# Last stage: the first expert's rows added on GpSimd, the stores on ScalarE's queue, the norm's factors behind the first rows

## The diff under test

GpSimd waits for the rows and adds the first expert's to `x1`; VectorE waits for that add and adds the second's. The stores are issued by ScalarE, the one of tile t-1 behind the root of tile t. SyncE loads the factors behind the rows of tile 0, and VectorE waits for them after its first add.

```diff
@@ -2401,11 +2401,17 @@
         out = sb("y_out", [P, 2, D])
         stat = sb("f_stat", [P, 3, NTT])
 
+        def store(eng, t):
+            n = min(P, NT - t * P)
+            eng.wait_ge(out_ready, t + 1)
+            eng.dma_start(a["y"][t * P:t * P + n, :], out[0:n, t % 2]).then_inc(stored[t % 2], 16)
+
         @block.sync
         def _(sp):
-            sp.dma_start(gain[:], a["norm_final"].to_broadcast([P, D])).then_inc(gain_loaded, 16)
             for t in range(NTT):
                 n = min(P, NT - t * P)
+                if t == 1:
+                    sp.dma_start(gain[:], a["norm_final"].to_broadcast([P, D])).then_inc(gain_loaded, 16)
                 if t >= NBUF:
                     sp.wait_ge(sum2, t - NBUF + 1)
                 sp.dma_start(y2[0:n, t % NBUF, :], e.y2_d.rearrange("(t j) d -> t (j d)", j=2)[t * P:t * P + n, :]).then_inc(loaded[t % NBUF], 16)
@@ -2414,10 +2420,8 @@
         def _(pool):
             for t in range(NTT):
                 n = min(P, NT - t * P)
-                pool.wait_ge(out_ready, t + 1)
-                pool.dma_start(a["y"][t * P:t * P + n, :], out[0:n, t % 2]).then_inc(stored[t % 2], 16)
-            for b in range(2):
-                pool.wait_ge(stored[b], 16 * ((NTT + 1 - b) // 2))
+                pool.wait_ge(loaded[t % NBUF], 16 * (t // NBUF + 1))
+                pool.tensor_tensor(e.x1[0:n, t], e.x1[0:n, t], y2[0:n, t % NBUF, 0:D], ALU.add).then_inc(sum1, 1)
 
         @block.scalar
         def _(act):
@@ -2428,19 +2432,21 @@
                 act.wait_ge(sq, t + 1)
                 act.activation(stat[0:n, 1, t:t + 1], stat[0:n, 0, t:t + 1], ACT.Sqrt, scale=1.0 / D,
                                bias=e.eps[0:n, 0:1]).then_inc(std, 1)
+                if t:
+                    store(act, t - 1)
+            store(act, NTT - 1)
+            for b in range(2):
+                act.wait_ge(stored[b], 16 * ((NTT + 1 - b) // 2))
 
         @block.vector
         def _(dve):
-            dve.wait_ge(gain_loaded, 16)
-
             def add(t):
                 n = min(P, NT - t * P)
-                dve.wait_ge(loaded[t % NBUF], 16 * (t // NBUF + 1))
-                dve.tensor_tensor(e.x1[0:n, t], e.x1[0:n, t], y2[0:n, t % NBUF, 0:D], ALU.add).then_inc(sum1, 1)
                 dve.wait_ge(sum1, t + 1)
                 dve.tensor_tensor(e.x1[0:n, t], e.x1[0:n, t], y2[0:n, t % NBUF, D:], ALU.add).then_inc(sum2, 1)
 
             add(0)
+            dve.wait_ge(gain_loaded, 16)
             for t in range(NTT):
                 n = min(P, NT - t * P)
                 if t + 1 < NTT:
```

## What the kernel has to compute

```python
def rmsnorm(x, g):
    x32 = x.astype(jnp.float32)
    y = x32 * lax.rsqrt(jnp.mean(x32 * x32, axis=-1, keepdims=True) + NORM_EPS)
    return (y * g).astype(x.dtype)
...
x = x + hier_moe(rmsnorm(x, norm_ffn), ...)   # two experts per token, their weighted rows are added
...
y_prompt = rmsnorm(xp, norm_final)            # 1024 tokens of 1024 values
y_sample = rmsnorm(xs, norm_final)            # 32 tokens
```

## Baseline

| what | value |
|---|---|
| time, median of 3 runs | 2001.43 us |
| profiled execution, its own time | 1997.73 us |
| its span | 1996.1 us |
| last stage, from its first load issue to the end | 1948.8 to 1996.1 us |
| VectorE busy in 1949.0 to 1996.1 us | 33.7 us |
| ScalarE busy there | 14.2 us |
| GpSimd busy there (issuing stores) | 4.9 us |
| bytes moved, 1953 to 1973 us | 420 to 424 GB/s |

### One profiled run, no edit

The page is one execution under the profiler, slowest core; times in us unless marked ns, Lnnn a source line. Parts: engine busy times, 40 slices in busy tenths (PEclk is TensorE's granted clock), DMA queues, the critical chain, the costliest instruction groups (busy, mean ns, idle before and its releaser), DMA issues. The chain is left out here.

```text
span 1996.1 us, 35205 instructions
## 1 busy us (share of the span) xinstructions
PE 1761.8 (88%) x15042; PEld 1048.7 (53%) x15042; DVE 761.3 (38%) x1549; ACT 395.8 (20%) x829; POOL 218.9 (11%) x216
## 2 busy tenths in 40 slices
PE   6999889989999699999999999698599819999980
PEld 4654455558788567676666666343455403333320
DVE  4112465522555723333333333379322411111116
ACT  3011344422333111111111111111000102111112
POOL 3000567510000000000000000000000131111100
PEclk9999999989999899999999999799599859999995
DMA  5602899850000001011111010821330047999946
GB/s 194 219 1 73 304 347 379 312 203 33 22 32 32 33 28 41 28 46 34 38 37 45 30 41 16 307 82 55 122 152 32 32 165 303 404 396 407 401 171 271
DMA packets 86460, 292.78 MB, mean 147 GB/s; under 512 B 18312, under 2 KB 28168, under 8 KB 75776
## 3 DMA queue, kind: packets, MB, share of 16 engines
q1 hardware_dynamic: 65712, 228.72, 30.3%
q0 software_dynamic: 19280, 56.49, 7.6%
q10 hardware_dynamic: 1312, 5.31, 0.8%
HBM read 254.44 MB, written 43.90 MB: 149 GB/s over the span
## 5 line engine op out<-in xcount | busy, mean ns | idle before, releaser
L1292 PE MATMUL gate_p<-rows,gate_w 128*128 128x352 f32 x768 | 284.2, 489 | 0.4 <-DMA gate_w<-in_w_in 0.4
L1046 PE MATMUL rw_pp<-rows,rw_w 128*128 128x264 f32 x896 | 205.0, 390 | 8.1 <-DMA rw_w<-in_w_in 8.1
L1046 PEld LDWEIGHTS rw_pp<-rows,rw_w 128*128 128x128 f32 x896 | 171.1, 192 | 40.4 <-DMA rw_w<-in_w_in 8.4
L1292 PEld LDWEIGHTS gate_p<-rows,gate_w 128*128 128x128 f32 x768 | 129.6, 190 | 54.3 <-issue 4.0
L1884 PE MATMUL x_p<-late 128*128 128x512 f32 (+1 forms) x288 | 128.8, 602 | 1.5 <-PEq L1607 1.5
L2153 PE MATMUL moe_gu<-wgu,rows 128*32 128x512 f32 (+1 forms) x640 | 124.3, 613 | 1.6 <-ACT rows L2171 1.2
L2153 PE MATMUL moe_gu<-late,rows 128*32 128x512 f32 (+1 forms) x640 | 122.6, 599 | 0.0
L1518 DVE TENSOR_TENSOR tl<-tl,scan_zb 128x256 f32<-128x256 f32 x64 | 26.9, 421 | 195.7 <-PE scan_zb L1306 195.7
L1661 POOL MEMSET empty<- 128x1056 int32 x1 | 1.0, 977 | 845.8 <-POOLq L1203 845.8
L1884 PEld LDWEIGHTS x_p<-late 128*128 128x128 f32 (+1 forms) x288 | 51.7, 184 | 66.4 <-issue 66.4
L1450 ACT COPY ys<-scan_yp 128x256 f32<-128x256 f32 x80 | 29.8, 372 | 226.4 <-PE scan_yp L1306 226.4
(11 more groups left out here) (384 smaller groups left out, 2948.4 us busy)
## 6 DMA issues: line engine op xcount, KB each, us to landing
wgu<-in_we_gu SPq DMA_DIRECT2D x16, 2048.0 KB, 13.6
late<-in_we_gu SPq DMA_DIRECT2D x16, 2048.0 KB, 12.4
wd<-in_we_down SPq DMA_DIRECT2D x16, 1024.0 KB, 9.5
late<-in_we_down SPq DMA_DIRECT2D x16, 1024.0 KB, 13.5
rows<-in_cache_v SPq DMA_DIRECT2D x44, 256.0 KB, 3.7
gate_rows<-u_rw SPq DMA_DIRECT2D x60, 176.0 KB, 1.8
rows<-in_cache_kT SPq DMA_DIRECT2D x34, 256.0 KB, 5.5
mix_gate<-gate_rows SPq DMA_DIRECT2D x16, 528.0 KB, 3.7
```

What stands on the lines that cost most here:

```text
L1046: mm = pe.matmul(pp[u % 2][:, c, 0:QN], w[:, n % 2, k, :], e.xnT[:, k, at:at + QN], start=(i == 0), stop=(i == KD - 1))
L1292: mm = pe.matmul(out[:, 0:GATE_N], gw[:, j % 2, k, :], e.xnT[:, k, at], start=(k == 0), stop=(k == KD - 1))
```

## On the chip

New time over old: 1.0019, so close to no change.

The changed kernel takes 2005.84 us (median of 33 runs) against 2001.43 us (33 runs). The ratio is 1.0019, with a 95% interval of 1.0012 to 1.0026: slower by 3.8 us, 2.4 to 5.2 (the ratio compares the runs with one another and is not quite the quotient of the two medians). The profiled execution has a span of 1998.5 us against 1996.1 us. All kernels here differ in the last stage alone, and the stages before it end some microseconds apart from one execution to the next, so the stage is also read by itself, from the issue of its first load to the end of the span. It has three stretches: up to the first add, from there to the end of the last product, and the last store.

What follows compares the result with a forecast made beforehand. VectorE paces the last stage; with GpSimd taking turns, rows at 1954.6 plus 20.7, 9.8 and 9.6 us reach 1994.7, and a tail of 8.0 ends the span near 2002.7, 6.6 us longer: 2008 us predicted, 1994 to 2014.

Steps and rivals of the forecast that it cites:

- The step that the two engines hold each other up, by taking turns: Last stage: GpSimd's adds and VectorE's instructions taken to alternate, so a tile costs the GpSimd add plus 1.23 plus 1.29 us.
- The row that it was read from: Span's start: a VectorE TENSOR_SCALAR took 1.54 us under GpSimd's 3.46 us float pass; the same form later took 0.76 us.
- The cost of a tile, 4.8 us: Last stage: GpSimd add of 2.3 us, middle of 1.22 and 3.46, plus 1.23 and 1.29; 1 us more than now.
- The order within the sum: Last stage: nine GpSimd adds, eight VectorE adds, seven or eight products until the last GpSimd add ends, 1994.7; then 8.0 us.
- The factors' load, taken as 1.3 us gained at the start: Last stage's start: 0.5 MB of factors at 420 GB/s no longer precede the first rows, which land at 1954.6, not 1955.9.
- The tail, taken as about unchanged by the stores' new queue: Last stage's end: 8.0 us from the last first-expert add to the end of the span, about as before.
- The sum: Rows at 1954.6, then 20.7, 9.8 and 9.6 us, tail 8.0: span ends near 2002.7, 6.6 us longer; about 2008 us.
- within 0.2%: Whole kernel's time: the outcome of a change within 0.2%, given chance 0.2, beside faster 0.22 and slower 0.58.
- The rival, 1994 us with the adds overlapping: Last stage: adds overlap VectorE at about 2.3 us each; 13 MB of loads and stores end it near 1989; faster 0.22.

## Looking back

### Why the prediction was right on the direction, and which of its terms were off

**The main cause.** The change is slower because GpSimd's adds and VectorE's add and product, all of which read two inputs from SBUF, exclude each other while they run. Where they met, VectorE's add took 3.36 us instead of 1.22 and its product 3.18 us instead of 1.28. Counted one after the other, nine GpSimd adds (two at 2.34 us, seven at about 2.1) and VectorE's nine adds and nine products at their old lengths make 42.0 us, an estimate, of the 42.9 us from the first add to the last product. Four runs bear it out. With both adds back on VectorE, and the rest of the change kept, the kernel took 2000.64 us (ratio to before 0.9993, 0.9982 to 1.0003) against 2005.84 us for the whole change (1.0019, 1.0012 to 1.0026), and the last stage 46.0 us against 50.3. With nine GpSimd adds on tiles of their own, which nothing waits for, added to that kernel, it took 2013.5 us. With memsets in their place, which read nothing, it took 2001.2 us, with all VectorE instructions at their old length. And with the factors in PSUM, under the GpSimd adds of the change, the product was back at 1.28 us and the kernel at 1999.79 us. The Trainium skill, page "SBUF — State Buffer", section "Who interferes with whom", says that a VectorE instruction with two SBUF inputs contends with a GpSimd one that reads SBUF and not with one that only writes. The adds at 3.36 us and the memsets at no cost agree with both halves.

The turns do not make up the whole 6.4 us by which the stretch from the first add to the last product grew. With both adds back on VectorE it was still 2.5 us longer than before the change; the adds on GpSimd account for the other 4.0 us.

**The step that the two engines hold each other up, by taking turns.** Right for the last stage, where it showed wherever a VectorE instruction came up behind a GpSimd add. The row that it was read from was thin ground: near the span's start one VectorE instruction took 1.54 instead of 0.76 us under a GpSimd pass, but it has one SBUF input, and in the last stage a product with one SBUF input ran beside GpSimd's adds at its old 1.28 us. The VectorE add right behind the early instruction has two SBUF inputs and took its usual 1.25 us (20.70 to 21.95 us) while the pass went on until 21.96. So that place does not show the turns of the last stage. What held up the early instruction was not tested, and that the step came true was in part luck.

**The cost of a tile, 4.8 us: a GpSimd add of 2.3 us, then VectorE's add and product.** Nearly right as a sum, with some luck: 2.3 us was only the middle between two bounds, 1.22 and 3.46 us. It is what an add takes with VectorE idle (2.34 us); in the turns it takes about 2.1 us (3.36 less 1.22), and seven of the nine adds were of that kind. The forecast implied 44.4 us between the first add and the end of the last product (from 1954.6 to 2002.7 less the last store's 3.7); measured were 42.9 us, against 36.4 before. The Trainium skill, page "GPSIMD Engine Reference", section "3.1 Elementwise — side-by-side cycle accounting", has 4497 ns for a GpSimd add with N=2048 in float32; half of that, 2.25 us, is an estimate for N=1024 from the page's figure, and the 2.34 us here lies close to it.

**The order within the sum.** The forecast let the last GpSimd add end 8.0 us before the end of the span. It ended at about 1985.8, 12.7 us before. While both had work, each tile of VectorE's (one add, one product) took 6.57 us and let two GpSimd adds pass. So GpSimd ran ahead, later waited for rows (0.27 and 2.73 us), and left VectorE a backlog to work through alone, where a tile took 2.5 us. No single tile cost 4.8 us. The sum of both engines' work was still the right thing to count, since one of them nearly always held the turn (42.0 of 42.9 us).

**The factors' load, taken as 1.3 us gained at the start.** Mis-sized, and its worth was misread: the first add came 2.2 us sooner. But the second tile's rows now stand behind the factors. With both adds on VectorE, and the rest of the change kept, VectorE waited 2.18 us for them. With a store that a product waited for longer (2.26 instead of 1.5 us), this brought the stretch from first add to last product to 38.9 us from 36.4, and so gave back the 2.4 us that this kernel had won at the start.

**The tail, taken as about unchanged by the stores' new queue.** Wrong. From the last product to the end of the span took 2.4 us with ScalarE issuing the last store and waiting for it, in the changed kernel and in the four runs above, against 3.7 us with GpSimd doing so. This 1.3 us is the one part of the change that lasts; it shows in the traces (46.0 against 47.3 us for the stage with both adds on VectorE) and is too small to be told from nothing in the times.

**The sum.** The terms missed all to one side: 1.5 us in the middle, 0.9 at the start, 1.3 at the end. The stage grew by 2.9 us and not by 6.6; the measured time rose by 3.8 us (2.4 to 5.2), to 2005.84 us where 2008 us was said. A rise of 0.19% also lies just inside what the forecast called within 0.2%, to which it gave a chance of 0.2, so the direction is clear of noise but the size is small.

**The rival, 1994 us with the adds overlapping,** did not happen. Even when the product was freed of the turns by holding the factors in PSUM, the adds still took them, products waited 3.9 us for stores and GpSimd 6.4 us for rows, and the time was 1999.79 us. Its sum also had a gap: 32 us of loads and stores from 1951 end at 1983, and the 6 us from there to the 1989 that it used were not accounted for.

### What to carry to other kernels

Before work is moved from VectorE to GpSimd, count the SBUF inputs on both sides: where both read two, the work is added and not overlapped, and here an add moved cost 2.1 us or more of the shared turn to save 1.2 us. Moving one input to PSUM took the product out of the turns (3.18 to 1.28 us); memsets, which only write, were free on GpSimd. GpSimd work that reads one input was not tried. And a load that is put behind the first tile delays the second: ask who waits next before an earlier start is counted as a gain.

### What the runs showed of the hardware

- In the turns the two engines went one instruction each, for as long as both had some. In the changed kernel VectorE's are 3.18 and 3.36 us and GpSimd's 3.3 us, one ending every 3.3 us on either engine; with GpSimd's nine unused adds five of them and five VectorE instructions alternate in 16.5 us. The waiting is part of the "busy" time; only a duration set against the same form's duration elsewhere shows it. In the changed kernel GpSimd's eight full adds show 24.0 us busy, while eight at 2.1 us would be 17 us.
- The last store of 32 rows, from the end of its product to the end of the span, took 3.7 us with GpSimd issuing it and waiting for it, and 2.4 us with ScalarE. Which of the two, the issue or the wait, makes the difference was not separated.
- The stages before the last, of the same code, ended up to 10 us apart: the last stage's first load was issued between 1947.61 and 1957.93 us in the profiled executions. That is more than any effect of this change, so the stage's own length, and not the span, tells the kernels apart in a trace.
